# Weight tiles split, loaded and multiplied in an explicit order of quarters, with the own-row quarters inside a wide tile

## The chip, the cores and the metric

One Trainium2 chip, eight cores, one launch. Every core runs the same program on its own inputs, without talking to the others. The metric is the device time of the slowest core in microseconds (us). Before the change it is 1032.0 us, the median of 3 runs (1031.83 to 1033.15).

## What is computed

One layer of a hybrid encoder. A prompt of 512 tokens and a sample of 32 tokens (544 columns together), model width 2048, go through a common input projection into 8 attention heads and 8 mLSTM heads, then an output projection and an MLP. Cut to what matters here:

```python
xn = rms_norm(x, p['norm1_w'])
aq, ak, av, mq, mk, mv, mo, mi, mf = split_in(xn @ p['w_in'])
# q, k: per-head rms_norm; attention over chunks; mq, mk: causal conv + SiLU
# ig, lf from mi, mf (the gates): cumulated sums and running maxima over the tokens
(C1, n1, m1), h = mlstm_prompt((C0, n0, m0), qh, kh, vh, ig, lf)
x = x + jnp.concatenate([att, ml], axis=-1) @ p['w_out']
hn = rms_norm(x, p['norm2_w'])
x = x + jnp.square(jax.nn.relu(hn @ p['w_up'])) @ p['w_down']
```

Everything is float32. The kernel gets this precision out of three faster passes: each operand is split in a high part (a copy rounded to a shorter mantissa, made by ScalarE) and a low part (the rest, a subtraction on VectorE), and TensorE multiplies high by high, high by low and low by high.

## The kernel before, in words

**Who does what.** Every core computes keys, values and the mLSTM key and value of all 8 heads for all 544 tokens ("wide" tiles: MK, K_, MV, V_), and the queries and output gates only for its own rows of tokens ("own-row" tiles: MQ, Q_, MO, 96 rows with padding). Then it does the output projection and the MLP for its own rows.

**Stage A, the input projection.** A weight tile is 128 x 2048 floats, 1 MB. `STREAM` lists the tiles: first the gate tile (entry 0, only 40 columns wide per chunk of 128 features, 320 KB), then per head the four wide tiles. The own-row tiles work on four heads at once and stand behind a wide tile of heads 0, 2 and 3: four of them (16 quarters) behind each of K_, MV and V_ of head 0 (`FIRST_AT`), two of them (8 quarters) behind each of MK, K_ and MV of heads 2 and 3 (`SECOND_AT`). Every tile is cut in four quarters of 512 columns. For each quarter ScalarE writes `w_hi` (L838) and VectorE `w_lo` (L1152); there are four places for them, so the split of quarter s+4 waits until TensorE has done quarter s (`quarter_done`). A wide quarter is 24 matmuls of 272 columns (L495), an own-row quarter 3 matmuls of 512 columns (L512).

**The order on each engine is written out by hand.** TensorE, ScalarE and VectorE each run one loop over `STREAM` and the quarters. In it, ScalarE and VectorE first issue `split(s + 4)` and then the other work that is attached to quarter q of tile (h, n): the wide bank of the tile before is evacuated, and the stages of the attention and the mLSTM of head h-1 follow. Since the split of s+4 waits for TensorE's quarter s, what is attached to quarter s runs when TensorE has finished it and is working on s+1 and later ones. As the engines take their instructions in order, attached work also holds back the next split. For head 0 the attached work on VectorE is: `gates` and the evacuation of MK at (K_, 1), `constants` at (K_, 2), `lambdas` and the evacuation of K_ at (MV, 0), `own_out` and `gate_scans` at (MV, 1). On ScalarE it is `norms` at (K_, 1), `log_sigmoid` at (K_, 2), `key_weights` at (MV, 2), which waits for the scans, and `own_rows` at (V_, 3). For later heads, `masked_max` (VectorE, L1336 and L1338) and `softmax` (ScalarE, L960) of the head before are attached to (K_, 2), `selection` (VectorE, L1352 to L1354) to (K_, 3).

**The start.** SyncE loads `x` in 8 pieces of two chunks, the gate tile behind the first, then the first wide tile. ScalarE loads all small constants `sm` and waits for them. For each of the 16 chunks ScalarE makes `x_hi` (L854) and VectorE `x_lo` (L1158), with the gate quarters between them; TensorE multiplies the gate tile as the chunks come. After that a second loop squares the chunks (ScalarE, L862), and sums the squares for the norm: even chunks on VectorE (L1174), odd ones on GpSimd (L427). The remaining quarters of the first wide tile are split in this loop.

**Loads.** Five raw buffers of 1 MB (`RING_A`); SyncE loads a tile when the one before it in the buffer has been split wholly.

**Stage B.** Output projection and MLP: 152 tiles of 1 MB, loaded into buffers of stage A as they come free at its end, split in halves (L1061, L1467) and multiplied (L736).

Of the kernel before, what the change touches and what calls it, by code (L numbers as in the profile page):

```python
# [57 lines left out]
FIRST_AT = {(0, K_): [(MQ, a) for a in range(PARTS)], (0, MV): [(Q_, a) for a in range(PARTS)],  # L58
            (0, V_): [(MO, a) for a in range(PARTS)]}
SECOND_AT = {(2, MK): [(MQ, 0), (MQ, 1)], (2, K_): [(MQ, 2), (MQ, 3)], (2, MV): [(Q_, 0), (Q_, 1)],  # L60
             (3, MK): [(Q_, 2), (Q_, 3)], (3, K_): [(MO, 0), (MO, 1)], (3, MV): [(MO, 2), (MO, 3)]}

STREAM = [None]
for _h in range(HEADS):
    for _n in WIDE:
        STREAM.append((_h, _n))
        STREAM += [(0, *_p) for _p in FIRST_AT.get((_h, _n), ())] + [(1, *_p) for _p in SECOND_AT.get((_h, _n), ())]
# [16 lines left out]

B_HALVES = 6
# [32 lines left out]
GATE_SPLITS = (0, 3, 6, 9)  # L118
KEY_SPLITS = (2, 4, 8, 12)
OWN_SPLIT = 13  # L120
AT_START = len(GATE_SPLITS) + 1 + len(KEY_SPLITS)


def outputs_at(p):

    return (V_, 0) if (p + 1, MV) in SECOND_AT else (MV, 3)


def build(nc, x_all, x_own, x_out, wgate, wcore, wmlp, smalls, masks, picks, c0_in, y_out, k_out, v_out, st_out, m_out, conv_out):
# [3 lines left out]
    with ctx:  # L133
# [107 lines left out]

        def own(h, n):

            return own_T[:, NARROW.index(n), h % PLACES, :]
# [25 lines left out]
        def own_of(h, n):  # L270
# [15 lines left out]
        def raw(j):
            s = raw_slot(j)
# [4 lines left out]
        LOADS, seen = [], [0] * RING_B  # L292
        for j_ in range(A_TILES + B_TILES):
            seen[raw_slot(j_)] += 16
            LOADS.append(seen[raw_slot(j_)])
# [4 lines left out]
        x_loaded = [sem(f"x_loaded{i}") for i in range(KT // 2)]  # L300
# [9 lines left out]
        x_hi_ready, x_lo_ready, x_sq, x_sum_even, x_sum_odd = (sem("x_hi_ready"), sem("x_lo_ready"), sem("x_sq"),  # L310
                                                               sem("x_sum_even"), sem("x_sum_odd"))
# [39 lines left out]
        def _(sp):  # L351
            def load(j):
                if j < A_TILES:
                    if j >= RING_A:
                        free(j - RING_A)
                    src = wcore[j - 1]
                else:
                    b = j - A_TILES
                    if b < RING_A:
                        free(j - RING_A)  # L360
                    elif b < RING_A + RING_M:

                        sp.wait_ge(quarter_done, 4 * (STREAM.index((1, MO, PARTS - 1)) + 1))
                    elif b < RING_B:

                        sp.wait_ge(quarter_done, 4 * (A_TILES - 1) + min(b - RING_A - RING_M + 1, 4))
                    elif b - RING_B < OUT_AT:

                        sp.wait_ge(direct_done, b - RING_B + 1)
                    else:  # L370

                        sp.wait_ge(b_lo_ready, 2 * (b - RING_B - OUT_AT + 1))
                    src = wcore[j - 1] if b < MLP_AT else wmlp[b - MLP_AT]
                if j == A_TILES + B_TILES - 1:

                    for g in range(4):
                        cols = slice(g * QUARTER, (g + 1) * QUARTER)
                        sp.dma_start(raw(j)[:, cols], src[:, cols]).then_inc(last_loaded[g], 16)
                    return
                sp.dma_start(raw(j), src).then_inc(raw_loaded[raw_slot(j)], 16)  # L380

            def free(j):

                sp.wait_ge(lo_ready, 4 * j + 4)

            for i in range(KT // 2):
                sp.dma_start(x_stage[:, 2 * i:2 * i + 2, :], x_all[:, 2 * i:2 * i + 2, :]).then_inc(x_loaded[i], 16)
                if i == 0:
                    sp.dma_start(raw(0)[:, 0:KT * GATE_W], wgate).then_inc(raw_loaded[0], 16)
            load(1)  # L390
            sp.dma_start(x_own_raw[:], x_own).then_inc(own_loaded, 16)
            for j in range(2, A_TILES + B_TILES):
                load(j)
# [6 lines left out]
        def _(pool):  # L400
# [77 lines left out]
        def _(pe):  # L478
            def wide_quarter(t, u, q):
# [5 lines left out]
                if q == 0 and u >= 2:  # L485

                    pe.wait_ge(wide_taken, u - 1)
# [1201 lines left out]
```

## Time and profile before

| what | value |
|---|---|
| median of 3 runs | 1032.0 us |
| span of the profiled execution, slowest core (core 1) | 1058.5 us |
| spans of cores 2, 3, 5, 6, 7 in it | 1029.3, 1026.5, 1029.4, 1027.8, 1026.3 us |
| TensorE busy on the slowest core | 97% |
| VectorE, ScalarE, GpSimd busy | 66%, 54%, 3% |
| loaded from memory | 226.88 MB |

In the profiled execution cores 0, 1 and 4 ran part of the time at a lower granted TensorE clock than the rest, which is why its span is longer than the timed runs; everything below is read on the cores 7, 3 and 5, whose spans fit the median. The page gives each engine's busy share, the span in 40 slices, and the chain of work that ended last; the timelines give single instructions with the idle time before them and what ended it. A TensorE matmul is shown longer than the distance to the next one, because they overlap: the pace is read from the starts.

### The profile page before, as it was taken

How to read it: one execution, taken by the hardware profiler on the slowest of the kernel's cores; microseconds unless marked ns; L12 is line 12 of the kernel's file. 1: busy time of each engine (PE TensorE's matmuls, PEld its weight loads, DVE VectorE, ACT ScalarE, POOL GpSimd, SP SyncE). 2: the span in 40 equal slices, each digit the busy share in tenths (PEclk: the TensorE clock that was granted, in tenths of full speed). 3: DMA queues.
4: the chain of work that ended last, by engine and by line, in shares of the span. 5: the costliest groups of instructions: out<-in, count | busy, mean ns of one | idle time of the engine just before them, and what ended most of it. 6: DMA issues, size and time to landing. Idle time of an engine off the chain costs nothing.

```text
span 1058.5 us, 14930 instructions; the slowest of 8 cores (1026.3 to 1058.5 us)
## 1 busy us (share of the span) xinstructions
PE 1022.5 (97%) x6020; PEld 850.0 (80%) x6020; DVE 702.7 (66%) x1062; ACT 576.8 (54%) x887; POOL 33.6 (3%) x62
## 2 busy tenths in 40 slices
PE   5899999999999999999999999999999999999897
PEld 4887899989989999999997787667777776766664
DVE  4867563665755545463635418889888998788785
ACT  5565542453544434242434317777777877676664
POOL 1410100000000000000000000000000000000000
PEclk9787888999999999999999759999999999999999
DMA  9564552245354222131318839999999999999993
GB/s 282 185 213 172 161 143 80 89 163 174 110 188 139 80 88 81 69 100 41 95 74 270 278 129 330 346 346 333 339 346 340 338 342 342 336 341 346 333 367 129
DMA packets 33573, 229.15 MB, mean 216 GB/s; under 512 B 4064, under 2 KB 4192, under 8 KB 6912
## 3 DMA queue, kind: packets, MB, share of 16 engines
q1 hardware_dynamic: 32112, 224.25, 62.1%
q0 software_dynamic: 1248, 3.74, 1.9%
q8 instruction: 47, 0.77, 0.3%
q14 instruction: 22, 0.18, 0.1%
q10 hardware_dynamic: 144, 0.22, 0.1%
HBM read 226.88 MB, written 1.30 MB: 216 GB/s over the span
## 4 chain that ended last, share of the span: by engine, by line
PE 78%; DMA 13%; DVE 5%; ACT 3%; issue 1%; ACTq 0%; DVEq 0%
PE psum L495 37%; PE psum L736 23%; DMA raw_a<-in_mlp 12%; PE psum L512 6%; PE psum L708 3%; PE psum L680 1%; DVE w_lo L1467 1%; DVE w_lo L1152 1%; PE psum L598 1%; PE psum L589 1%; PE psum L600 1%; PE psum L580 1%; DMA sm<-in_small 1%; PE psum L582 1%; PE psum L712 1%
## 5 line engine op out<-in xcount | busy, mean ns | idle before, releaser
L1152 DVE TENSOR_TENSOR w_lo<-raw_a,w_hi 128x512 fp32r<-128x512 f32 (+1 forms) x228 | 156.4, 694 | 193.8 <-ACT w_hi L838 190.0
L838 ACT ACTIVATE w_hi<-raw_a 128x512 fp32r<-128x512 f32 (+1 forms) x228 | 140.5, 623 | 234.7 <-PE psum L495 218.7
L495 PE MATMUL psum<-x_hi,w_hi 128*128 128x272 f32 (+1 forms) x1056 | 228.6, 299 | 15.8 <-DVE w_lo L1152 15.7
L495 PE MATMUL psum<-x_hi,w_lo 128*128 128x272 f32 (+1 forms) x1056 | 224.3, 295 | 0.0
L495 PE MATMUL psum<-x_lo,w_hi 128*128 128x272 f32 (+1 forms) x1056 | 223.9, 294 | 0.0
L495 PEld LDWEIGHTS psum<-x_hi,w_hi 128*128 128x128 f32 (+1 forms) x1056 | 171.4, 194 | 19.6 <-DVE w_lo L1152 16.2
L495 PEld LDWEIGHTS psum<-x_lo,w_hi 128*128 128x128 f32 (+1 forms) x1056 | 171.0, 194 | 0.6
L495 PEld LDWEIGHTS psum<-x_hi,w_lo 128*128 128x128 f32 (+1 forms) x1056 | 170.2, 194 | 0.6
L736 PE MATMUL psum<-b_first,mix_hi 128*96 128x512 f32 x216 | 68.9, 400 | 0.0
L1467 DVE TENSOR_TENSOR w_lo<-raw_a,w_hi 128x1024 fp32r<-128x1024 f32 x48 | 57.2, 1221 | 14.8 <-ACT w_hi L1061 14.2
L1467 DVE TENSOR_TENSOR b_first<-raw_x,b_first 128x1024 fp32r<-128x1024 f32 x48 | 57.3, 1222 | 11.7 <-ACT b_first L1061 11.1
L1467 DVE TENSOR_TENSOR w_lo<-raw_x,w_hi 128x1024 fp32r<-128x1024 f32 x48 | 57.1, 1220 | 4.7 <-ACT w_hi L1061 3.8
L1061 ACT ACTIVATE w_hi<-raw_x 128x1024 fp32r<-128x1024 f32 x48 | 49.4, 1055 | 13.2 <-PE psum L736 7.0
L1467 DVE TENSOR_TENSOR b_four<-raw_x,b_four 128x1024 fp32r<-128x1024 f32 x23 | 28.1, 1222 | 42.0 <-ACT b_four L1061 42.0
L736 PE MATMUL psum<-b_first,hid_hi 128*96 128x512 f32 x168 | 52.7, 394 | 1.8 <-DVE hid_lo L1521 1.1
L1061 ACT ACTIVATE w_hi<-raw_a 128x1024 fp32r<-128x1024 f32 x48 | 48.8, 1051 | 9.3 <-DMA raw_a<-in_mlp 4.6
L1061 ACT ACTIVATE b_first<-raw_x 128x1024 fp32r<-128x1024 f32 x48 | 49.0, 1051 | 8.6 <-PE psum L736 5.4
L736 PEld LDWEIGHTS psum<-b_first,mix_hi 128*96 128x96 f32 x216 | 35.0, 165 | 14.6 <-issue 0.2
L736 PE MATMUL psum<-w_hi,mix_hi 128*96 128x512 f32 x108 | 42.8, 397 | 0.4 <-DVE mix_lo L1504 0.4
L736 PE MATMUL psum<-b_first,mix_lo 128*96 128x512 f32 x108 | 43.1, 399 | 0.0
L512 PE MATMUL psum<-w_hi,mine_hi 128*96 128x512 f32 x96 | 40.8, 425 | 2.2 <-DVE w_lo L1152 2.1
L736 PE MATMUL psum<-w_hi,mix_lo 128*96 128x512 f32 x108 | 42.6, 394 | 0.0
(322 smaller groups left out, 1783.3 us busy)
## 6 DMA issues: line engine op xcount, KB each, us to landing
raw_a<-in_core SPq DMA_DIRECT2D x66, 1024.0 KB, 6.1
raw_x<-in_mlp SPq DMA_DIRECT2D x61, 1024.0 KB, 25.5
raw_a<-in_mlp SPq DMA_DIRECT2D x55, 1024.0 KB, 24.9
raw_x<-in_core SPq DMA_DIRECT2D x12, 1024.0 KB, 12.3
raw_m<-in_mlp SPq DMA_DIRECT2D x11, 1024.0 KB, 25.4
x_stage<-in_x SPq DMA_DIRECT2D x8, 544.0 KB, 11.8
raw_m<-in_core SPq DMA_DIRECT2D x2, 1024.0 KB, 7.4
rows<-gate_rows POOLq DMA_DIRECT2D x8, 144.0 KB, 5.9
```

The source lines that it names most:

```text
L495: last = nc.tensor.matmul(out[:, half, :], w[:, s % 4, i * m:(i + 1) * m], x[:, k, half * HB:(half + 1) * HB], start=k == 0 and n_ == 0, s ...
L512: last = nc.tensor.matmul(psum[0:W, 4, :], x[:, k, :], w[:, s % 4, :], start=k == 0 and n_ == 0, stop=k == KT - 1 and n_ == 2)
L580: nc.tensor.matmul(psum[:, 5, :], q_blk[:], k_T[:, 0:SEQ], start=True, stop=True)
L582: nc.tensor.matmul(psum[:, 6, c * W:(c + 1) * W], mk_T[:, c * P:(c + 1) * P], mq_T[:], start=True, stop=True)
L589: last = nc.tensor.matmul(psum[:, 7, c * W:(c + 1) * W], prob[:, c * P:(c + 1) * P], sel[:], start=True, stop=True)
L598: nc.tensor.matmul(psum[:, 6, W:2 * W], v_tok[:, c, :], aT[:, c, :], start=c == 0, stop=c == NCH - 1)
L708: last = nc.tensor.matmul(psum[:, bank, at:at + W], tile[:, o:o + P], sT[:, c, :], start=c == 0, stop=False)
L736: last = nc.tensor.matmul(out, x, b_half(part, half)[:, cols], start=start and n_ == 0, stop=stop and n_ == 2)
L838: nc.scalar.activation(w_hi[:, s % 4, 0:n_], raw(t)[:, q * n_:(q + 1) * n_], ACT.Copy).then_inc(hi_ready, 1)
L1061: nc.scalar.activation(b_half(0, half), raw(A_TILES + OUT_AT + i)[:, half % 2 * HALF:(half % 2 + 1) * HALF], ACT.Copy).then_inc(b_hi_ready, 1)
L1152: nc.vector.tensor_tensor(w_lo[:, s % 4, 0:n_], raw(t)[:, q * n_:(q + 1) * n_], w_hi[:, s % 4, 0:n_].bitcast(f32), ALU.subtract).then_inc( ...
L1467: nc.vector.tensor_tensor(b_half(1, half), raw(A_TILES + OUT_AT + i)[:, half % 2 * HALF:(half % 2 + 1) * HALF], b_half(0, half).bitcast(f3 ...
```

## The change

- **The order of the quarters is written out.** `weave()` builds `ORDER`, a list of (tile, quarter), and `AT`, its inverse. All engines, and the loads, walk through `ORDER`.
- **The gate tile and the first wide tile are interleaved** quarter by quarter, and on TensorE chunk by chunk (`first_quarter`): 6 matmuls of the gate and 6 of MK per chunk. The gate has a bank of its own.
- **Own-row quarters stand in two blocks inside a wide tile**: for head 0, eight after quarter 2 and eight after quarter 3; for heads 2 and 3, four and four. Before, all stood after quarter 3.
- **Loads are by quarter**: 256 KB each (2 KB per partition instead of 8 KB) into a ring of 20 quarters; one semaphore for two quarters. SyncE weaves the first eight quarters between the pieces of `x`, the first of which are single chunks.
- **The sums of squares are all on VectorE**, inside the loop that splits `x`; so are ScalarE's squares. GpSimd does none. The norm takes 2 matmuls instead of 4, and the own-row norm is done apart (`own_norm`), TensorE's at (K_, 3), ScalarE's at (MV, 0).
- **The norm weights are loaded first**, 16 KB by themselves, and ScalarE waits only for these at the start.
- **Work attached for head 0 moves**: VectorE `gates` to (K_, 2), the evacuation of MK to (K_, 3), `constants` to (MV, 0), `gate_scans` stays at (MV, 1), `lambdas` and the evacuation of K_ go to (MV, 2). ScalarE `log_sigmoid` goes to (K_, 3). For the later heads, what is attached to (K_, 2) and (K_, 3) stays there.

The core of the diff:

```diff
+OWN_IN = {(0, K_): (MQ, (0, 0, 8, 8)), (0, MV): (Q_, (0, 0, 8, 8)), (0, V_): (MO, (0, 0, 8, 8))}
+OWN_IN_SECOND = {(2, MK): (MQ, 0, (0, 0, 4, 4)), (2, K_): (MQ, 2, (0, 0, 4, 4)), (2, MV): (Q_, 0, (0, 0, 4, 4)),
+                 (3, MK): (Q_, 2, (0, 0, 4, 4)), (3, K_): (MO, 0, (0, 0, 4, 4)), (3, MV): (MO, 2, (0, 0, 4, 4))}
...
+            for q in range(4):
+                if t == 1:
+                    ORDER.append((0, q))
+                ORDER.append((t, q))
+                ORDER.extend(own[:counts[q]])
+                del own[:counts[q]]
...
+SPLIT_AT_X = {0: (0, 1), 3: (2, 3), 7: (4, 5), 11: (6, 7)}
+X_CHUNKS = ((0, 1), (1, 2)) + tuple((k, k + 2) for k in range(2, KT, 2))
...
+            def load_quarter(s):
+                t, q = ORDER[s]
+                if s >= RING_Q:
+                    sp.wait_ge(lo_ready, s - RING_Q + 1)
...
+                    sp.dma_start(raw_quarter(s), wproj[t - 1, q]).then_inc(quarter_loaded[s % RING_Q // 2], 16)
...
-            for k in range(3, KT, 2):
-                pool.wait_ge(x_sq, k + 1)
-                if k > 3:
-                    pool.wait_ge(x_sum_odd, (k - 3) // 2)
-                nc.gpsimd.tensor_tensor(x_stage[:, 1, :], x_stage[:, 1, :], x_stage[:, k, :], ALU.add).then_inc(x_sum_odd, 1)
...
+            def first_quarter(q):
+                pe.wait_ge(lo_ready, done(1, q))
+                for i in range(4):
+                    k = 4 * q + i
+                    pe.wait_ge(x_lo_ready, k + 1)
+                    for t, m in ((0, GATE_W), (1, P)):
+                        out, s = wide_bank(t) if t else gate_bank(), AT[t, q]
...
             def split(s):
...
+                act.wait_ge(quarter_loaded[s % RING_Q // 2], 32 * (s // RING_Q + 1))
                 if s >= 4:
                     act.wait_ge(quarter_done, s - 3)
...
+            act.dma_start(sm[:, 0:S_N2], smalls[:, 0:S_N2]).then_inc(norm1_loaded, 16)
+            act.dma_start(sm[:, S_N2:S_ALL], smalls[:, S_N2:S_ALL]).then_inc(smalls_loaded, 16)
...
+                dve.wait_ge(x_hi_ready, k + 1)
                 nc.vector.scalar_tensor_tensor(out=x_lo[:, k, :], ...)
+                for s in SPLIT_AT_X.get(k, ()):
+                    split(s)
+                if k > 1:
+                    add_squares(k - 1)
...
+            TAKE, TAKE_AT = {K_: MK, MV: K_, V_: MV}, {(0, K_): 3, (0, MV): 2}
+            for s, (t, q) in enumerate(ORDER):
+                if s + 4 >= AT_START:
+                    split(s + 4)
+                if t == 0 or len(STREAM[t]) == 3:
+                    continue
...
+                elif (n, q) == (K_, 2):
+                    gates()
+                elif (n, q) == (MV, 0):
+                    constants()
+                elif (n, q) == (MV, 1):
+                    gate_scans()
+                elif (n, q) == (MV, 2):
+                    lambdas()
```

## Rows read from the trace of the kernel before

**Rows 1.** Spans and mean granted clock of the cores.
```profile
core 5: 1029.4 us, clock 0.993
...
core 7: 1026.3 us, clock 0.995
```

**Rows 2.** Windows, core 7: us, busy (instructions) of PE, PEld, DVE, ACT, POOL, clock, DMA.
```profile
30.00:40.00 10.00, 5.27 (x40) 5.05 (x39) 9.86 (x7) 8.98 (x14) 9.28 (x6) 0.83 0.63 220
...
640.00:860.00 220.00, 218.68 (x974) 152.51 (x973) 195.54 (x192) 169.54 (x192) 0.00 (x0) 1.00 1.00 340
```

**Rows 3.** Timeline of TensorE, core 7: start us, us, what, [idle before <- what ended it].
```profile
8.17 0.68 PE L495 MATMUL psum<-x_hi,w_hi 128*40 128x272 f32 x2 [8.17 <-DVE w_lo L1152]
...
16.00 0.44 PE L495 MATMUL psum<-x_hi,w_hi 128*40 128x272 f32 x2
...
39.15 0.82 PE L495 MATMUL psum<-x_hi,w_hi 128*128 128x272 f32 x2 [4.73 <-DVE w_lo L1152]
...
43.38 0.41 PE L495 MATMUL psum<-x_hi,w_hi 128*128 128x272 f32 x2
...
50.16 1.99 PE L528 MATMUL psum<-x_stage,ones 128*128 128x272 f32 x8
```

**Rows 4.** The same timeline of TensorE on core 3.
```profile
8.21 0.67 PE L495 MATMUL psum<-x_hi,w_hi 128*40 128x272 f32 x2 [8.21 <-DVE w_lo L1152]
...
12.01 0.45 PE L495 MATMUL psum<-x_hi,w_hi 128*40 128x272 f32 x2 [0.86 <-DVE x_lo L1158]
```

**Rows 5.** Timeline of VectorE, core 7, in the first 30 us.
```profile
18.42 2.87 DVE L1158 SCALAR_TENSOR_TENSOR x_lo<-x_stage,sm,x_hi 128x544 fp32r<-128x544 f32 x4
...
26.03 0.73 DVE L1174 TENSOR_TENSOR x_stage<-x_stage 128x544 f32<-128x544 f32 x1 [0.95 <-ACT x_stage L862]
```

**Rows 6.** Timeline of GpSimd, core 7.
```profile
28.76 11.53 POOL L427 TENSOR_TENSOR x_stage<-x_stage 128x544 f32<-128x544 f32 x6 [0.17 <-ACT x_stage L862]
```

**Rows 7.** Timeline of ScalarE, core 7, in the first 30 us.
```profile
20.66 1.39 ACT L854 ACTIVATE x_hi<-x_stage,sm 128x544 fp32r<-128x544 f32 x2 [0.46 <-DMA x_stage<-in_x]
...
24.26 1.74 ACT L862 ACTIVATE x_stage<-x_stage 128x544 f32<-128x544 f32 x3
```

**Rows 8.** The chain that ended last, core 7: start us, us, what.
```profile
58.38 11.13 PE psum L512 x48
...
81.89 1.42 PE psum L512 x6
...
86.69 9.27 PE psum L512 x39
```

**Rows 9.** Timeline of VectorE, core 7, in K_ and MV of head 0.
```profile
54.57 0.72 DVE L1214 TENSOR_TENSOR gz<-rows,rstd 40x544 f32<-40x544 f32 x1 [2.80 <-ACT rstd_own L846]
...
56.65 0.28 DVE L1248 COPY mk_u<-sm 128x3 f32<-128x3 f32 x1
...
57.49 0.68 DVE L1152 TENSOR_TENSOR w_lo<-raw_a,w_hi 128x512 fp32r<-128x512 f32 x1
...
77.42 0.70 DVE L1223 SCALAR_TENSOR_TENSOR gl<-gb,gl 8x544 f32<-8x544 f32 x1
...
83.27 0.69 DVE L1152 TENSOR_TENSOR w_lo<-raw_a,w_hi 128x512 fp32r<-128x512 f32 x1
```

**Rows 10.** Timeline of ScalarE, core 7: the splits behind the key weights.
```profile
85.28 2.19 ACT L838 ACTIVATE w_hi<-raw_a 128x512 fp32r<-128x512 f32 x4
```

**Rows 11.** Window of core 3 around the same stall, columns as in rows 2.
```profile
80.00:90.00 10.00, 7.54 (x30) 4.96 (x29) 6.94 (x15) 5.98 (x12) 0.00 (x0) 0.83 0.30 106
```

**Rows 12.** The chain, core 7, in K_ of head 2 and the tiles behind it.
```profile
207.05 3.23 PE psum L495 x24
...
214.45 0.69 DVE w_lo L1152
...
216.37 3.03 PE psum L512 x12
219.39 6.01 PE psum L495 x48
```

More of the change, by code:

```diff
@@ L390, in _ @@
-            load(1)
+                sp.dma_start(raw(b), src).then_inc(raw_loaded[raw_slot(b)], 16)
+            loaded = 0
+            for i, (a, b) in enumerate(X_CHUNKS):
+                sp.dma_start(x_stage[:, a:b, :], x_all[:, a:b, :]).then_inc(x_loaded[i], 16)
+                if i % 2 == 0 and loaded < 8:
+                    load_quarter(loaded)
+                    load_quarter(loaded + 1)
+                    loaded += 2
+            load_quarter(loaded)
             sp.dma_start(x_own_raw[:], x_own).then_inc(own_loaded, 16)
-            for j in range(2, A_TILES + B_TILES):
-                load(j)
+            for s in range(loaded + 1, A_QUARTERS):
+                load_quarter(s)
@@ L394, in _ @@
+            for b in range(B_TILES):
+                load(b)
             for g in range(4):
@@ L478, in _ @@
         def _(pe):
+            def first_quarter(q):
[5 more added lines that the diff above has]
+                        out, s = wide_bank(t) if t else gate_bank(), AT[t, q]
+                        for n_, (w, x) in enumerate(((w_hi, x_hi), (w_hi, x_lo), (w_lo, x_hi))):
+                            for half in range(2):
+                                last = nc.tensor.matmul(out[:, half, :], w[:, s % 4, i * m:(i + 1) * m],
+                                                        x[:, k, half * HB:(half + 1) * HB],
+                                                        start=k == 0 and n_ == 0, stop=k == KT - 1 and n_ == 2)
+                        if i == 3:
+                            last.then_inc(quarter_done, 1)
             def wide_quarter(t, u, q):
-                s = 4 * t + q
-                m = P if t else GATE_W
-                out = wide_bank(u)[0:m]
-                if q == 0 and u >= 2:
+                s, out = AT[t, q], wide_bank(u)
+                if q == 0 and u > 2:
                     pe.wait_ge(wide_taken, u - 1)
@@ L523, in norms, with own_norm @@
                 pe.wait_ge(consts_ready, 1)
-                pe.wait_ge(x_sum_even, KT // 2 - 1)
-                pe.wait_ge(x_sum_odd, KT // 2 - 1)
+                pe.wait_ge(wide_taken, 1)
+                pe.wait_ge(x_sum, KT - 1)
                 for half in range(2):
-                    for i in range(2):
-                        nc.tensor.matmul(psum[:, 5 + half, 0:HB], ones[:], x_stage[:, i, half * HB:(half + 1) * HB],
-                                         start=i == 0, stop=i == 1)
+                    last = nc.tensor.matmul(psum[:, 5 + half, 0:HB], ones[:], x_stage[:, 0, half * HB:(half + 1) * HB],
+                                            start=True, stop=True)
+                last.then_inc(norm_done, 1)
+            def own_norm():
                 pe.wait_ge(own_sum, 1)
```

411 lines of the change are left out of this document (202 added, 209 removed).

## The prediction, made before the changed kernel was built

> **What bounds the kernel now.** I read the spans of the cores first. Core 7 takes 1026.3 us and core 5, the slowest with an undisturbed clock, 1029.4 us [rows 1]; the median of the timed runs is 1032.0 us, 2.6 us above core 5. I work on core 7, which shows the same pattern at an earlier start, make the sum of differences there, and apply it to core 5. The windows come next. From 640 to 860 us TensorE is busy for 218.68 of 220 us, and DMA is full at 340 GB/s [rows 2]. Stage B is thus bound twice, and its loads can't begin before stage A gives its buffers back: what stage A gains or loses moves the end one for one, and nothing in the change touches stage B. Stage A is TensorE-bound wherever side work is hidden. Its gaps stand at the start: from 30 to 40 us TensorE is busy for 5.27 us, at a clock of 0.83 [rows 2]. The timeline shows why. TensorE stops for 4.73 us until 39.15, waiting for a low part of VectorE, and runs at half clock until 43.38 [rows 3]. VectorE is meanwhile 9.86 us busy with 7 instructions, 1.4 us each [rows 2], although a sum alone takes 0.73 us [rows 5]: GpSimd does six sums in 11.53 us beside it [rows 6], and each slows the other. Another gap, of 2.7 us, lies in the own-row part behind MV: 9 matmuls of 0.23 us in the 4.8 us from 81.89 to 86.69 [rows 8].
>
> **Paces.** A wide quarter takes 6.01/2 = 3.01 us [rows 12], a matmul in it 0.125 us. An own-row quarter takes 11.13/16 = 0.70 us [rows 8]. A split takes 0.62 us on ScalarE and 0.69 us on VectorE, 1.38 us from TensorE's last matmul to the split's end. After TensorE's quarter s, the splits to s+3 are done, so side work is covered by the time of s+1 to s+3 and, while the split of s+4 goes ahead of it, of s+4. Wide quarters cover 3 us each, own-row quarters 0.7. That is what the blocks change: quarter 2 of a wide tile used to be followed by quarter 3, and is now followed by own-row quarters.
>
> **The start.** Before, MK ends when K_ begins, two quarters ahead of the norm: 50.16 - 6.02 = 44.14 us [rows 3]. After it, TensorE does gate and MK together, 192 matmuls x 0.125 = 24.1 us, as the chunks come. It starts at 8.17 us now [rows 3]. The changed start waits for less of `x` and of `sm`, but for one 512-column split more (1.3 us); no row shows the first landings apart, so I bound it by 6.5 and 9 us and take 8.0, next to the present one. The first stretch runs at half clock: 7.8 us long on core 7 (8.17 to 16.00), 3.8 us on core 3 (8.21 to 12.01) [rows 3, 4]. It costs half its length, 1.9 to 3.9 us; I take 2.4, as TensorE has more to do per chunk and pauses less. MK ends at 8.0 + 24.1 + 2.4 = 34.5 us: **-9.6 us**, bounds -11 to -7.5. The cover: VectorE has per four chunks four low parts at 0.72 us, four sums at 0.65 to 0.73 us and 0.9 us of splits, 6.4 to 6.7 us [rows 5], against 6.0 us of TensorE. It starts over 1 us earlier and gains 2 us in the slow stretch, so its 16 chunks (about 26 us from 6.8) end at 32 to 33 us, just as TensorE wants the last; if this cover is gone it costs 1 to 3 us. ScalarE has 0.70 + 0.58 us a chunk [rows 7], less. Of the loads, the last piece of `x` landed at 20.66 us [rows 7]; 1 MB of MK now stands ahead of it, 3.1 us at 340 GB/s [rows 2]: 23.8 us, wanted near 30.
>
> **K_ of head 0.** Before: 44.14 to 58.38 + 11.13 = 69.51 [rows 8], 25.4 us. The changed one has four wide quarters (12.0), sixteen own-row ones (11.1) and half of the norm matmuls (1.0 of 1.99 [rows 3]) plus 0.2: 24.3 us, and two new stalls. First, `gates` (56.65 - 54.57 = 2.08 us [rows 9]) now follows quarter 2. The next split ends 1.38 + 2.08 + 0.65 = 4.1 us after quarter 2, and the four own-row quarters that are ready last 2.8 us: stall 1.3. Second, after quarter 3 ScalarE has `log_sigmoid`, three functions of about 0.65 us (544 columns, as in [rows 7]), and VectorE the evacuation of MK (0.84 us [rows 9], beside it): 0.62 + 1.95 + 0.55 + 0.69 = 3.8 us against 2.9: stall 0.9. Together 26.5 us: **+1.1 us** (0 to 2). GpSimd's clearing of the scan rows, which the scans wait for, now waits for ScalarE's own-row norm at (MV, 0), and its turn comes two to three us ahead of the scans'; I cost it at 0, and if the clears are late the first stall of MV grows by as much.
>
> **MV of head 0.** It begins at T = 69.51. VectorE begins the scans at 77.42 and ends the split behind them at 83.96 [rows 9], T+7.9 and T+14.45. Before, quarters 2 and 3 both covered that: own-row work began at 81.89 and stopped for 2.7 us in all [rows 8]. Now quarter 2 ends at T+9.4 and three ready own-row quarters at T+11.5: stall 3.0. One quarter runs; the next split waits until ScalarE is through with the key weights at 85.28 [rows 10], so TensorE resumes at T+17.2 as before (86.69 [rows 8]): stall 2.0. The remaining 12 own-row quarters and quarter 3 make it T+28.6 against (86.69 + 9.27) - T = 26.45: **+2.2 us**. The clock: a pause of 4.73 us was followed by 4.2 us at half clock [rows 3], and even the shorter stalls here took core 3 to 0.83 [rows 11]. Two pauses of 5.0 us with 0.7 us of work between them should do as the first: half of 4.2, **+2.1 us** (0 to 2.1). V_ keeps its side work at quarters 0, 1 and 3, within cover: 0.
>
> **Heads 2 and 3.** `masked_max` and `softmax` stay at (K_, 2). In the chain before, quarter 2 ends at 210.28 and the split five quarters on ends at 215.14 [rows 12], 4.86 us later. Quarter 3 and two own-row quarters and more covered it but for 0.2 us (own-row work resumes at 216.37 [rows 12]). Now four own-row quarters of 2.78 us follow, and quarter 3 itself waits for that split: stall 2.1, **+1.9 us each, +3.7 for two** (2.5 to 4). In MK and MV of these heads nothing long is attached to quarter 2, and TensorE's own small work behind quarter 3 or 2 covers: 0. The rest of stage A is unchanged.
>
> **Loads.** 224 issues of 256 KB replace 56 of 1 MB. No row shows 256 KB pieces by themselves in this stage. An own-row stretch takes 20 quarters, 5.2 MB, in 26 us: 200 GB/s, against the 340 shown with large ones. I take 0, bounds 0 and the rival below.
>
> **Sum.** -9.6 + 1.1 + 2.2 + 2.1 + 3.7 = -0.5 us on a span of 1029.4: 1028.9, and with 2.6 us around it **1031.5 us**. The gain of the start is real and is given back in the new order.
>
> **Rivals.**
> *B, the clock holds and the start gains fully:* no loss behind MV (-2.1) and a start 0.9 better: 1028.5 us. For it speaks that core 7 kept its clock behind the present pauses of MV (39 matmuls in 9.27 us [rows 8]); against it, that the pauses double.
> *C, slower: the clock also falls behind each stall of K_ in heads 2 and 3.* Core 3 lost 0.17 x 10 us of full pace, 1.7 us [rows 11], by stalls of the same total. Twice 1.7: 1035 us. It decides when a lone pause of 2.1 us suffices on the slowest core; against it, core 7 kept its clock after 2.7 us.
> *D, slower: small loads.* At half of 340 GB/s, the last chunk lands near 36 us and each stretch of head 0 takes 31 us instead of 26 once the ring is used up: some +14 us, 1045. For it: rows of 2 KB; against it: `x` came in pieces of 4.3 KB rows at full rate.
> *E, VectorE is the bound of the start:* the loop takes 3 to 4 us more, 1035 us; the change then doesn't do what it says.
>
> The Trainium skill's page "DMA: Bandwidth & Descriptors", section "Anatomy of one DMA", has a fit of 2.0 us plus bytes over 436 GB/s for one transfer on the software path; by it a lone 256 KB load takes an estimated 2.6 us, and if such loads didn't overlap the kernel would be far slower than even D. The trace has no row of 256 KB loads in this stage that could settle it.
>
> **How the numbers follow.** Forecast 0.38, B 0.30, C 0.18, D 0.06, E 0.08. The forecast's own range is 1029.5 to 1033.5. 80% range: 1026.5 to 1036.5, from B's fast end to C's and E's slow ends. 0.2% (2.1 us) is about what a measurement can tell from no change. Faster: nearly all of B and a small part of the forecast, 0.33. Slower: D, most of C and E, 0.26. Same: 0.41.
>
> **What would show it.** MK's last matmul at 34 to 36 us with no idle ahead of it, and no GpSimd sums; a stall near 1.3 us in K_'s first block; stalls near 3.0 and 2.0 us in MV's first block and a clock below 1.0 there; two stalls near 2.1 us ahead of quarter 3 in K_ of heads 2 and 3. I am wrong if the order lets side work slip behind the blocks, if loads end idle times of ScalarE, or if TensorE waits for `x_lo` beyond the first chunks.

## The result, and the profile after

The changed kernel takes 1037.9 us. In three of its five runs cores of one die were held at a lower clock for long (the median of all five is 1057.6 us), and such runs are left out here and in every comparison below. The ratio to the kernel before is 1.0047, with a 95% interval of 1.0028 to 1.0066 (the plain ratio of the medians, 1037.9 to 1032.0, is 1.0057): it is slower by about half a per cent. Forecast were 1031.5 us and a range from 1026.5 to 1036.5.

The spans of three cores in the profiled execution, of 1037.94 us; [rows 1] are those of before:

```profile
core 3: 1036.1 us, clock 0.990
...
core 5: 1027.5 us, clock 0.996
...
core 7: 1035.6 us, clock 0.992
```

Core 7 is 9.3 us longer than before, core 5 is 1.9 us shorter. Of the 9.3 us stage A makes 6.1; the other 3.2 are in stage B, which took 429.8 us on this core before and 433.0 now. Over the cores stage B's length didn't change: its median was 430.9 us (429.2 to 437.6 on cores 2 to 7) and is 431.2 (428.9 to 433.1). What a single core gains or loses there is not put down to the change. The windows of core 7 (columns as in [rows 2]) show where TensorE was not at full pace:

```profile
30.00:40.00 10.00, 10.00 (x82) 9.82 (x81) 9.64 (x12) 7.25 (x10) 0.00 (x0) 1.00 1.02 314
70.00:80.00 10.00, 5.21 (x24) 3.44 (x23) 8.80 (x20) 5.26 (x10) 0.00 (x0) 0.87 0.37 97
210.00:220.00 10.00, 7.85 (x39) 6.50 (x37) 4.71 (x10) 5.12 (x10) 0.00 (x0) 0.83 0.53 133
290.00:300.00 10.00, 7.93 (x39) 6.80 (x40) 4.79 (x10) 5.63 (x11) 0.00 (x0) 0.83 0.51 138
640.00:860.00 220.00, 218.07 (x970) 151.74 (x969) 193.60 (x191) 166.54 (x189) 0.00 (x0) 1.00 1.00 340
```

The hole at 30 to 40 us is closed: 10.00 us busy against 5.27. In its place there are three later ones, each with a clock below 1.00. In the middle of stage B (last row) TensorE and the loads are as busy as before. TensorE's timeline names them, with the idle time in brackets:

```profile
9.06 0.67 PE L529 MATMUL psum<-x_hi,w_hi 128*40 128x272 f32 x2 [9.06 <-DVE w_lo L1214]
...
34.63 0.42 PE L546 MATMUL psum<-x_hi,w_hi 128*128 128x272 f32 x2
...
48.65 0.48 PE L562 MATMUL psum<-w_hi,mine_hi 128*96 128x512 f32 x1 [1.13 <-DVE w_lo L1214]
...
58.65 0.47 PE L562 MATMUL psum<-w_hi,mine_hi 128*96 128x512 f32 x1 [0.98 <-DVE w_lo L1214]
...
76.15 0.48 PE L562 MATMUL psum<-w_hi,mine_hi 128*96 128x512 f32 x1 [3.03 <-DVE w_lo L1214]
...
78.83 0.74 PE L562 MATMUL psum<-w_hi,mine_hi 128*96 128x512 f32 x1 [1.76 <-DVE w_lo L1214]
...
212.68 0.52 PE L546 MATMUL psum<-x_hi,w_hi 128*128 128x272 f32 x2 [2.15 <-DVE w_lo L1214]
...
265.82 0.47 PE L562 MATMUL psum<-w_hi,mine_hi 128*96 128x512 f32 x1 [0.91 <-DVE w_lo L1214]
...
267.06 0.47 PE L562 MATMUL psum<-w_hi,mine_hi 128*96 128x512 f32 x1 [0.30 <-DVE w_lo L1214]
...
292.07 0.53 PE L546 MATMUL psum<-x_hi,w_hi 128*128 128x272 f32 x2 [2.14 <-DVE w_lo L1214]
```

L546 is a wide quarter, L562 an own-row quarter. K_ of head 0 starts at 34.63 us, against 44.14 worked out from [rows 3]. Every pause that the blocks were to bring is there. The clock behind them shows in the pace: from 214.1 us on, pairs of wide matmuls start 0.45 us apart instead of 0.25, for 3.4 us by the clock record of the trace. I call that a half-clock stretch.

VectorE's timeline gives the cause of the pauses at 212.68 and 265.82:

```profile
208.52 0.69 DVE L1214 TENSOR_TENSOR w_lo<-raw_a,w_hi 128x512 fp32r<-128x512 f32 x1 [4.41 <-ACT w_hi L891]
209.13 0.69 DVE L1407 TENSOR_TENSOR prob<-psum,sm 128x512 f32<-128x512 f32 x1
209.85 0.69 DVE L1409 TENSOR_REDUCE neg_max<-prob 128x1 f32<-128x512 f32 x1
211.94 2.50 DVE L1214 TENSOR_TENSOR w_lo<-raw_a,w_hi 128x512 fp32r<-128x512 f32 x4 [1.40 <-ACT w_hi L891]
...
262.39 0.79 DVE L1373 SCALAR_TENSOR_TENSOR mk_T<-mk_T,silu_e 128x512 f32<-128x512 f32 x2 [2.51 <-ACT own_e L999]
...
265.09 0.68 DVE L1214 TENSOR_TENSOR w_lo<-raw_a,w_hi 128x512 fp32r<-128x512 f32 x1
```

Between two splits at 208.52 and 211.94 lie `masked_max` and the wait for ScalarE, which has `softmax` first (3.4 us); four own-row quarters of 0.7 us don't cover that. The split at 265.09 waited for `silu` (L1373) and `qk` (L1381 to L1390), attached to (V_, 3) of the head before; it came 1.0 us after the block had begun (264.06). In (2, MK), with the same block and the same side work, the split came at 184.71, 2.0 us ahead of the block (186.71), and there is no pause. Why the two differ by 3 us was not traced.

**The ledger by stage.** A head's time is read from one `mean_squares` (L611) to the next, the end of stage A from the first matmul of L790.

| core 7, us | before | after | difference |
|---|---|---|---|
| K_ of head 0 starts | 44.14 | 34.63 | -9.5 |
| K_ (to MV's start) | 25.2 | 26.9 | +1.7 |
| MV (to V_'s start) | 26.4 | 31.2 | +4.8 |
| head 1 | 49.0 | 49.6 | +0.6 |
| head 2 | 73.9 | 77.5 | +3.6 |
| head 3 | 74.0 | 79.0 | +5.0 |
| stage A ends | 596.5 | 602.6 | +6.1 |

On core 5 heads 2 and 3 take 75.9 and 77.5 us, and stage A ends 0.6 us later than before. It has the same pauses, but the clock fell only once, in MV. Each further fall costs 1.55 us: a head 2 with one takes 77.5 us, one without 75.9. Over the eight cores stage A ends between 598.6 and 603.1 us.

### The profile page after: what moved, and what is told of

It is laid out like the page before. It is cut to its first block, busy times and chain, and to the rows that moved or that the text cites. A ratio compares the mean times of both kernels' runs of the same rounds, so it can differ in the third digit from the quotient of the medians.

```text
span 1036.1 us, 15098 instructions; the slowest of 8 cores (1027.5 to 1036.1 us)
## 1 busy us (share of the span) xinstructions
PE 992.2 (96%) x6016; PEld 820.7 (79%) x6016; DVE 698.6 (67%) x1070; ACT 575.5 (56%) x887; POOL 21.2 (2%) x55
## 4 chain that ended last, share of the span: by engine, by line
PE 70%; DMA 17%; DVE 7%; ACT 3%; issue 2%; POOL 0%; SPq 0%; ACTq 0%; POOLq 0%
PE psum L546 32%; PE psum L790 21%; DMA raw_a<-in_mlp 16%; PE psum L562 5%; PE psum L529 3%; DVE b_first L1533 2%; PE psum L762 2%; PE psum L734 1%; DVE w_lo L1214 1%; ACT w_hi L891 1%; PE psum L632 1%; PE psum L650 1%; DVE mk_T L1349 1%; PE psum L641 1%; PE psum L652 1%
## 5 line engine op out<-in xcount | busy, mean ns | idle before, releaser
L1214 DVE TENSOR_TENSOR w_lo<-raw_a,w_hi 128x512 fp32r<-128x512 f32 (+1 forms) x228 | 152.4, 684 | 194.1 <-ACT w_hi L891 193.8
L546 PE MATMUL psum<-x_hi,w_hi 128*128 128x272 f32 x992 | 210.6, 294 | 4.3 <-DVE w_lo L1214 4.3
L546 PE MATMUL psum<-x_hi,w_lo 128*128 128x272 f32 x992 | 206.2, 289 | 0.0
L546 PE MATMUL psum<-x_lo,w_hi 128*128 128x272 f32 x992 | 206.0, 289 | 0.0
L546 PEld LDWEIGHTS psum<-x_hi,w_hi 128*128 128x128 f32 x992 | 158.2, 190 | 8.9 <-DVE w_lo L1214 5.2
L546 PEld LDWEIGHTS psum<-x_lo,w_hi 128*128 128x128 f32 x992 | 157.4, 190 | 0.0
L546 PEld LDWEIGHTS psum<-x_hi,w_lo 128*128 128x128 f32 x992 | 156.2, 190 | 0.0
L790 PE MATMUL psum<-b_first,mix_hi 128*96 128x512 f32 x216 | 67.9, 395 | 0.0
L790 PE MATMUL psum<-b_first,hid_hi 128*96 128x512 f32 x168 | 52.8, 395 | 3.8 <-DVE hid_lo L1587 1.9
L562 PE MATMUL psum<-w_hi,mine_hi 128*96 128x512 f32 x96 | 39.7, 413 | 8.1 <-DVE w_lo L1214 8.1
L790 PEld LDWEIGHTS psum<-b_first,mix_hi 128*96 128x96 f32 x216 | 34.4, 162 | 14.2
L790 PE MATMUL psum<-w_hi,mix_hi 128*96 128x512 f32 x108 | 43.4, 402 | 0.4 <-DVE mix_lo L1570 0.4
L790 PE MATMUL psum<-w_hi,mix_lo 128*96 128x512 f32 x108 | 43.2, 400 | 0.0
L790 PE MATMUL psum<-w_lo,mix_hi 128*96 128x512 f32 x108 | 43.1, 399 | 0.0
```

What stands on the lines that cost most here:

```text
L546: last = nc.tensor.matmul(out[:, half, :], w[:, s % 4, i * P:(i + 1) * P], x[:, k, half * HB:(half + 1) * HB], start=k == 0 and n_ == 0, s ...
L562: last = nc.tensor.matmul(psum[0:W, 4, :], x[:, k, :], w[:, s % 4, :], start=k == 0 and n_ == 0, stop=k == KT - 1 and n_ == 2)
L790: last = nc.tensor.matmul(out, x, b_half(part, half)[:, cols], start=start and n_ == 0, stop=stop and n_ == 2)
L1214: nc.vector.tensor_tensor(w_lo[:, s % 4, 0:n_], raw_quarter(s)[:, 0:n_], w_hi[:, s % 4, 0:n_].bitcast(f32), ALU.subtract).then_inc(lo_read ...
```

## The experiments

The first four kernels ran on one chip, the next six on another, the last on a third. The times of chips differ, so each ratio is to the kernel before on the same chip. What separates the theories best is the end of stage A, which agrees within 1 to 3 us among the cores of a run whose clock kept up (4.5 in the changed kernel, whose cores differ in their falls). It comes from the one profiled execution of each kernel.

### The blocks undone, all or by part

```diff
-OWN_IN = {(0, K_): (MQ, (0, 0, 8, 8)), ...          # head 0
+OWN_IN = {(0, K_): (MQ, (0, 0, 0, 16)), ...
-OWN_IN_SECOND = {(2, MK): (MQ, 0, (0, 0, 4, 4)), ... # heads 2 and 3
+OWN_IN_SECOND = {(2, MK): (MQ, 0, (0, 0, 0, 8)), ...
```

Both edits:

> The changed kernel, but every own-row block stands behind quarter 3 again (16 in head 0, 8 in heads 2 and 3); the early start, the quarter loads and the attachments stay. Theory 1 (the start's 9.5 us are real, and the blocks give them back): K_ of head 0 keeps one stall of 0.9 us behind log_sigmoid (+0.6 against before), MV takes 26.5 us as before, heads 2 and 3 take 73.9 and 74.1 us: -9.5 + 0.6 = about 9 us less than before, 1023 to 1025. Theory 2 (the clock falls a fixed number of times in a run whatever the stalls are): heads 2 and 3 still lose 1.7 us each somewhere and MV 2: 1028 to 1030. Theory 3 (quarter loads or the load order cost it): 1034 to 1037.

The second edit alone:

> The changed kernel, with only the own-row blocks of heads 2 and 3 back behind quarter 3. Theory 1: both 2.1 us stalls, the two small ones in (3, MK) and the half-clock stretches behind them go together, 3.6 + 5.0 = 8.6 us on core 7 and 5.5 us on core 5; the slowest core ends near 1028, time 1029 to 1031. Theory 2 (clock falls only move): 1033 to 1034.

The first edit alone:

> The changed kernel, with only the own-row blocks of head 0 back behind quarter 3. Theory 1: K_ 26.9 to 25.9 us, MV 31.2 to 26.5, head 1 loses its 0.6 us: -6.4, time 1031 to 1032, while heads 2 and 3 keep their 2.1 us stalls with a half-clock stretch behind each. Theory 2: MV only gets its stalls back (3 us), the clock falls as often: 1033 to 1034.5.

Measured, with the medians of the cores whose mean clock kept above 0.985:

| kernel | stage A ends at | head 2, head 3 | span, median | ratio of time, 95% interval |
|---|---|---|---|---|
| before | 597.6 | 73.9, 74.0 | 1035.5 | 1 |
| changed | 602.2 | 75.9 to 77.5, 77.5 to 79.1 | (other chip) | 1.0047 (1.0028 to 1.0066) |
| all undone | 588.3 | 73.9, 73.8 | 1027.3 | 0.9974 (0.9946 to 1.0002) |
| heads 2, 3 undone | 594.3 | 73.9, 73.8 | 1029.7 | 1.0078 (1.0047 to 1.0109) |
| head 0 undone | 595.7 | 75.9 to 77.4, 77.5 to 79.1 | 1034.2 | 0.9985 (0.9968 to 1.0003) |

The stage A ends of before and changed are from their profiled executions on another chip. In stage A theory 1 holds: head 0's blocks cost 594.3 - 588.3 = 6.0 us, those of heads 2 and 3 595.7 - 588.3 = 7.4 us, together 13.4 against the 13.9 that the changed kernel stands behind the one with all undone, and 9.3 us of the start's gain is left there. Head 1 falls back to 49.0 us wherever head 0's blocks are undone. Theory 2 falls for these stretches: with the pauses of heads 2 and 3 every half-clock stretch in them goes. Theory 3 falls as well.

The time doesn't follow; of theory 1's three times only the one for head 0 undone (1031 to 1032 us, a ratio of 0.999 to 1.000) lies in the measured interval. The spans of ordinary cores fall by 8.2 us with all undone, the time by 0.26%, which is not clear of none; and the kernel with heads 2 and 3 undone is slower than the one before on its chip (1.0078), although its stage A ends 3.3 us earlier. (The changed kernel itself was not run on this chip, so what undoing its blocks gains in time, other than in stage A, is not shown.) The spans of two cores of the profiled run with all undone show why:

```profile
core 1: 1021.2 us, clock 0.997
...
core 7: 1038.3 us, clock 0.979
```

One core of eight was held at half clock (1.2 of 2.4 GHz) for 37.5 us by the trace's clock record, at the end of stage A (in other executions once for 34.1 and once for 20.5 us), and the time is that of the slowest. None of my theories had that. Such a core has a mean clock of 0.973 to 0.983 in most cases. For the executions that were not profiled only the mean is known, and a core counts as held below when it is under 0.985.

### The tuned start

`norms` one quarter earlier, `gates`, `log_sigmoid`, `constants` and the own-row norm with it, and the scans from (MV, 1) to (MV, 0), on top of all blocks undone:

```diff
-                elif (n, q) == (K_, 2):
+                elif (n, q) == (K_, 1):
                     gates()
...
-                elif (n, q) == (MV, 1):
+                elif (n, q) == (MV, 0):
                     gate_scans()
```

> As the first of these four, with the side work of head 0 one or more quarters earlier: norm behind (K_, 0), own-row norm and gates behind (K_, 1), log_sigmoid and the constants behind (K_, 2), scans behind (MV, 0) instead of (MV, 1), evacuation of K_ behind (MV, 1). Theory 1 with the rule that quarter s+1 to s+3 cover side work: the 0.9 us of log_sigmoid go, and MV's pauses fall from 2.7 us to 0.7: 3 us less than the first, 1020 to 1022. Rival: the 9 us cover of scans and evacuation (8.8 us) doesn't hold and key_weights holds ScalarE back as before: MV gains nothing, 1023 to 1024.

Stage A ends at 584.6 us, 3.7 before the version it builds on (3 expected), and MV has no pause at all; that version had two, 0.72 and 1.73 us. The median of ordinary spans is 1023.3 us, 12.2 less than before. The ratio is 0.9958 (0.9937 to 0.9980): in 9 of 10 runs at least one core had a clock near 0.980 and a span of about 1034 us.

### One pause put back

In the kernel with the tuned start, (3, K_) alone gets its block back:

```diff
-                 ..., (3, K_): (MO, 0, (0, 0, 0, 8)), ...
+                 ..., (3, K_): (MO, 0, (0, 0, 4, 4)), ...
```

> As the kernel with the tuned start, but with one of the blocks of the change put back, in (3, K_): a lone 2.1 us pause of TensorE near 280 us. Theory 1 (the 37.5 us stretches at half clock near the end of stage A, which single cores showed in the kernels that keep TensorE busy without a break, need an unbroken run; a pause in the middle takes them away for 2.1 us plus at most 1.6 us of half clock): no core of an undisturbed run has a mean clock below 0.985, and the time is 0.990 of the kernel before's. Theory 2 (they come from the earlier start or by chance, the pause does nothing): 2 or 3 of 8 cores in a run show 0.979, ratio 0.997 to 0.999.

0.9867 (0.9796 to 0.9937): 1025.3 us, with one core of 48 held. Theory 1 looked right. But the chip was another one, so both kernels ran once more, side by side on this second chip:

> The kernel with the tuned start and no block inside a wide tile, once more, beside the next one on the same chip. Theory 1 (without a pause in the middle of stage A the 37.5 us stretch at half clock at the head of the sample's value products comes on single cores often): 2 or 3 of 8 cores per run at a mean clock of 0.98, ratio 0.995. Theory 2 (how often it comes is a matter of the chip, not of the pause): as often here as in the next one.

> The kernel with the tuned start and one block in (3, K_), a 2.1 us pause, once more. Theory 1: at most one core in 50 at a mean clock of 0.98; ratio 0.987 to 0.990, better than the one before although its stage A is 1.6 to 3.2 us longer. Theory 2: as many cores at 0.98 as in the kernel without the pause, and a time some 2 us above it.

0.9946 (0.9902 to 0.9990) without the pause and 0.9944 (0.9900 to 0.9988) with it. On this chip 9 of 48 cores were held without the pause and 9 of 144 with it (both runs of that kernel together). Five further runs of the kernel without the pause stand outside the 48, each with four or five cores near 0.98 or below, so 9 of 48 is low rather than high. With the pause the stretch came less often and didn't go away; theory 1's "one core in 50" is missed, theory 2's "as often" as well. The pause isn't what decides, either: the kernel before has no such pause in heads 2 to 7, and none of its 208 cores on the first chip was held. It costs its own 2 us in stage A (586.4 against 584.4, and 1.5 more where the clock falls behind it), and in time the two come out alike.

Where the stretch begins is the same in all kernels. TensorE on core 5 of the kernel without the pause, held, and then on core 4, not held; the same sixteen matmuls take 3.54 and 2.02 us:

```profile
565.40 3.54 PE L762 MATMUL psum<-sT,raw_a 128*128 128x96 f32 x16 [0.55 <-ACT sT L1136]
```

```profile
568.08 2.02 PE L762 MATMUL psum<-sT,raw_a 128*128 128x96 f32 x16
```

and the windows of core 5 around it:

```profile
550.00:565.00 15.00, 14.28 (x90) 9.89 (x88) 6.90 (x16) 3.81 (x10) 0.00 (x0) 1.00 1.00 342
565.00:600.00 35.00, 34.60 (x145) 31.86 (x146) 6.38 (x9) 5.71 (x10) 0.53 (x1) 0.51 0.42 136
```

It is the sample's value products, 16 matmuls of 96 columns a head (L762). They take 19 us at full clock and some 34 on a core that is held through them. On every held core of the profiled runs compared here the clock falls within 0.6 us of their first matmul: at 570.6 us with all blocks undone, at 575.2 and 577.2 with heads 2 and 3 undone, at 565.5 to 566.5 with the tuned start, at 568.7 to 569.2 with the pause, and once in the kernel before, on core 1 of its profiled run (595.4 us). So the place goes with a step of the program, and not with a time since the last long pause. Every core, held or not, pauses for 0.55 us just ahead of that step. What tips a core there is open; no run varied that step.

### A block behind another quarter

The changed kernel, with the first block of (2, K_) and (3, K_) one quarter earlier:

```diff
-                 ..., (2, K_): (MQ, 2, (0, 0, 4, 4)), ...
+                 ..., (2, K_): (MQ, 2, (0, 4, 0, 4)), ...
```

> The changed kernel, but in (2, K_) and (3, K_) the first block of four own-row quarters stands behind quarter 1 instead of quarter 2. masked_max and softmax behind quarter 2 are then followed by quarter 3 again. Theory 1 (what counts is what stands behind the quarter with the side work, not that there are blocks): the 2.1 us pauses and the half-clock stretches behind them go; head 2 takes 73.9 us, head 3 75.0 (two pauses of 1.2 us together stay in (3, MK)). Theory 2 (blocks inside a wide tile cost by themselves, by transfers or bank turns): both heads stay at 76 to 79 us.

Head 2 takes 73.9 us and head 3 75.8 (0.8 above what was expected: the two pauses in (3, MK), 0.90 and 0.30, stayed, and two of 0.3 us came in (3, K_)). No core had a half-clock stretch in either head, and stage A ends at 596.0 us against 602.2 of the changed kernel. The pause at quarter 3 of (2, K_), core 5, and the window it is in:

```profile
217.43 0.49 PE L546 MATMUL psum<-x_hi,w_hi 128*128 128x272 f32 x2 [0.33 <-DVE w_lo L1214]
```

```profile
200.00:220.00 20.00, 19.67 (x131) 16.85 (x130) 10.57 (x21) 10.56 (x23) 0.00 (x0) 1.00 0.64 175
```

0.33 us in place of 2.15, with the same number of own-row quarters inside the tile. What costs is that short quarters stand behind the quarter with the side work; that tiles are interleaved costs nothing that shows in head 2, which takes 73.9 us as in the kernel before. Theory 2 falls.

### Pauses of graded length

Does a lone pause of 2 us tip the clock? VectorE repeats an evacuation in heads 4 to 7 of the kernel with the tuned start:

```diff
+                    for i in range({3: 10, 4: 11, 5: 12, 6: 13}.get(h, 0) if n == V_ else 0):
+                        link(nc.vector.tensor_tensor(two(OUTS[n][:]), src, two(rstd[:]), ALU.mult))
```

> As the kernel with the tuned start, but VectorE's evacuation of V_ (same result) is repeated 10, 11, 12 and 13 times more behind (MK, 0) of heads 4, 5, 6 and 7, 0.75 us each, so that TensorE pauses once in each, by about 0.6, 1.3, 2.1 and 2.8 us. Theory 1 (a lone pause of about 2 us is enough for the clock to fall behind it on most cores): no half-clock stretch in head 4, some from head 6 on, on nearly all cores in head 7. Theory 2 (the falls in heads 2 and 3 had to do with the own-row work around them): none in any of the four heads. With Theory 1 the heads take 55.7 us plus pause plus 1.6 us where it falls. No core has a stretch of 37.5 us.

I had mis-sized them, taking the evacuation to start behind quarter 0 of MK, whereas VectorE comes to it 11 us into the tile. The pauses were 6 to 7.4 us on core 3 (4.5 to 7.4 over all cores), and with each of the four the clock was at half for 3.4 to 10.2 us on all eight cores. Stretches of 37.5 or 41 us came as well on six cores, at the end of stage A, which theory 1 had excluded; the time of this kernel is not compared. With 1, 2, 3 and 4 repeats:

> As the kernel with the tuned start, with VectorE's evacuation of V_ repeated 1, 2, 3 and 4 times more in heads 4 to 7 (the first try with 10 to 13 gave pauses of 6 to 7.4 us). Each repeat takes 0.75 us and nothing covers it: pauses of about 0.6, 1.3, 2.1 and 2.8 us. Theory 1 (a lone pause of about 2 us tips the clock on some cores, a shorter one doesn't): no half-clock stretch behind the first, few behind the second, some of 3.4 us behind the third, and on nearly all cores behind the fourth. Theory 2: none before the fourth.

TensorE, core 0:

```profile
328.55 0.30 PE L623 MATMUL psum<-ident,v_T 128*128 128x128 f32 x1 [0.56 <-issue]
...
440.70 0.30 PE L623 MATMUL psum<-ident,v_T 128*128 128x128 f32 x1 [0.58 <-issue]
...
497.92 0.30 PE L623 MATMUL psum<-ident,v_T 128*128 128x128 f32 x1 [1.33 <-issue]
```

Three pauses of up to 1.33 us on eight cores in place of four of up to 2.8, and no half-clock stretch in heads 4 to 7. As no pause came near 2 us, the two theories stay undecided here; the pauses in heads 2 and 3 tell more. Behind a pause of 2.13 to 2.15 us in head 2 or 3 the clock fell in 25 of 48 cases: 11 of 16 in the changed kernel, 7 of 16 with head 0 undone, 7 of 16 with the single pause. It isn't always the same cores: of the kernel with the single pause, cores 0, 1 and 3 fell in one execution and 1, 4, 5 and 7 in the other. So 2.1 us lies where it turns; for a single pause nothing was measured between 1.3 and 2.1. Two pauses close together do it with less: in MV of head 0, where all blocks or those of head 0 are undone, pauses of 0.72 and 1.74 us with 2 us of work between them were followed by a fall on 10 of 16 cores.

### The sums on GpSimd again

The tuned start, with the squares of the odd chunks added by GpSimd as in the kernel before:

```diff
+            for k in range(3, KT, 2):
+                pool.wait_ge(x_sq, k + 1)
...
+                nc.gpsimd.tensor_tensor(x_stage[:, 1, :], x_stage[:, 1, :], x_stage[:, k, :], ALU.add).then_inc(x_sum_odd, 1)
```

> As the kernel with the tuned start (no blocks), but GpSimd adds the squares of the odd chunks again, as in the kernel before; gate and MK stay together. Theory 1 (a sum on GpSimd slows every VectorE instruction beside it, from 0.72 to about 1.3 us, and GpSimd takes 1.9 us a sum): VectorE loses more than the eight sums (5.7 us) that it is spared, MK ends 1 to 4 us later than 34.5 us or the norm's matmuls, two quarters' time less away, wait 3 us or more for the last sum. Theory 2 (the gain of the start comes from gate and MK together alone): MK ends at 34 to 35 us and the wait ahead of the norm stays at 0.8 us or falls.

The groups of core 7 up to 46 us (the third row is the tuned start's, on the same core), one low part with the sum of GpSimd beside it (lines of two timelines), and TensorE's wait ahead of the norm on core 3:

```profile
L1255 DVE SCALAR_TENSOR_TENSOR x_lo<-x_stage,sm,x_hi 128x544 fp32r<-128x544 f32 x16 | 17.6, 1110 | 8.6 <-ACT x_hi L921 8.6
...
L473 POOL TENSOR_TENSOR x_stage<-x_stage 128x544 f32<-128x544 f32 x7 | 11.4, 1631 | 21.3 <-ACT x_stage L913 21.3
```

```profile
L1245 DVE SCALAR_TENSOR_TENSOR x_lo<-x_stage,sm,x_hi 128x544 fp32r<-128x544 f32 x16 | 12.6, 787 | 8.6 <-ACT x_hi L913 8.6
```

```profile
15.23 1.65 POOL L473 TENSOR_TENSOR x_stage<-x_stage 128x544 f32<-128x544 f32 x1 [10.45 <-ACT x_stage L913]
...
15.81 1.64 DVE L1255 SCALAR_TENSOR_TENSOR x_lo<-x_stage,sm,x_hi 128x544 fp32r<-128x544 f32 x1 [0.17 <-ACT x_hi L921]
```

```profile
43.01 2.07 PE L585 MATMUL psum<-x_stage,ones 128*128 128x272 f32 x8 [2.76 <-issue]
```

A low part takes 1110 ns in the mean, against 787 with all sums on VectorE. On core 3 MK ends at 37.1 us against 34.8, the wait ahead of the norm is 2.76 us against 0.81, and the first `mean_squares` comes at 123.5 us against 118.3. Of these 5.2 us, 0.9 are the norm's own, as this edit also brings back its 4 matmuls (2.07 us against 1.16). Theory 1 holds, although the wait stayed under its 3 us: taking GpSimd out of the start is worth some 4 us by itself. The rest of the start's gain comes with the other edits of the start, which no run took apart. The Trainium skill's page "SBUF — State Buffer", section "SBUF: two separate sides", says that a VectorE instruction with two SBUF inputs and a GpSimd one that reads SBUF exclude each other for their whole length. The rows agree: the low part that began at 15.81 us, beside a sum of GpSimd, ended 0.57 us after the sum did (16.88), and alone it takes 0.79.

## Why the prediction was wrong

**Right, by its steps.** The start: MK was to end at 34.5 us and ended at 34.6 (-9.5 against -9.6), though by luck: TensorE began at 9.06 us, not 8.0, and lost less to the slow first stretch, and the two misses cancel. The pauses of K_ in head 0: 1.3 and 0.9 forecast, 1.13 and 0.98 measured. Those of MV: 3.0 and 2.0 forecast, 3.03 and 1.76 measured, with half clock behind them on all eight cores, so rival B falls. So does E, as MK ended on time with VectorE making all the sums. The pause in K_ of heads 2 and 3: 2.1 forecast, 2.15 and 2.14 measured. V_ unchanged, at 25.3 us. The loads: 256 KB pieces came at 314 GB/s between 30 and 40 us, in 3.9 us from issue to landing by the profile's page. V_ is one of the stretches that rival D wanted at 31 us instead of 26, and of ScalarE's waits for its splits on core 7 one of 1.6 us was for a load, so rival D falls. The fit of the Trainium skill's page "DMA: Bandwidth & Descriptors", section "Anatomy of one DMA", is for one transfer on the software path and gives an estimated 2.6 us for a lone load of that size; these, issued by SyncE and overlapping, took 1.3 us longer.

**Failed: the clock in heads 2 and 3.** The term "stall 2.1, +1.9 each" took the pause alone. The clock fell behind 11 of the 16, at 1.55 us each; a core with both, as core 7, loses 3.1 us. That was rival C, to which I gave 0.18 because core 7 had kept its clock through 2.7 us of pauses before. That one core said little: in the trace of before, behind the same pauses of MV, the clock fell on cores 3 and 4 (0.91 between 80 and 100 us) and kept on 2, 5, 6 and 7. In the same place, under the same pause, about half of the cores fall. Of the eight cores four had both falls, and a cost that hits half of the cores has to be charged in full. Rival C's 1035 us was too low as well, by the two steps that follow.

**Failed: "In MK and MV of these heads nothing long is attached to quarter 2", put at 0.** True of quarter 2, but `silu` and `qk` of (V_, 3) and the evacuation of V_ at (MK, 0) are still queued on VectorE when the first block of (3, MK) asks for its splits: two pauses, 1.2 us. I looked only at the side work of the block's own tile.

**Failed: "The rest of stage A is unchanged".** Head 1 lost 0.6 us. (V_, 3) of head 0 used to be followed by 16 own-row quarters, 11 us; now by 8. GpSimd's chain from `own_rows` to `work_ready` now ends too late for the squares of head 0. Its timeline, and the wait of ScalarE's squares for it:

```profile
115.91 0.50 POOL L483 DMA_DIRECT2D out_m<-gm_end  x1
121.13 0.21 POOL L487 MEMSET mv_tok<- 128x129 f32 x1 [4.72 <-DMA out_m<-gm_end]
...
122.61 0.21 POOL L492 MEMSET q_blk<- 128x128 f32 x1
```

```profile
122.94 0.66 ACT L979 ACTIVATE sq<-k_T 128x544 f32<-128x544 f32 x1 [0.45 <-POOL q_blk L492]
```

The cores bear it out. On cores 4 and 5 the squares don't wait, and head 1 takes 49.1 us; on core 7 they wait 0.45 us and it takes 49.6, on core 0 1.14 us and it takes 50.3. In the kernel before the chain was 6 us early (119.05 against 125.50 us), and with head 0's blocks undone no core waits and head 1 is back at 49.0. The length of the chain varies by core with the landing that GpSimd waits for (4.72 us here, 4.09 on core 5, 5.39 on core 0).

**Sizes.** K_ +1.7 against +1.1, MV with its clock +4.8 against +2.2 and +2.1. A small part of the miss of K_ is that its end before was put at 69.51 us, where MV begins at 69.35. Together on core 7: -9.5 + 1.7 + 4.8 + 0.6 + 3.6 + 5.0 = +6.2 (the row shows +6.1), where the sum had -0.5. Of the missing 6.6 us the clock in heads 2 and 3 makes 3.1, (3, MK) 1.2, the terms of K_ and MV in head 0 1.1, head 1 0.6, and the pauses of K_ in heads 2 and 3 0.6 (4.3 against 3.7). On core 5, where I applied the sum, the end of stage A moved by +0.6: there it was off by 1.1. That choice was a mistake too: the time is that of the slowest core, and the falls of the clock decide which one it is.

**Failed: "what stage A gains or loses moves the end one for one", for a single core.** It holds for the median of the cores, but stage B alone differs by several us from core to core and run to run. Core 4, which I had set aside before as running at a lower clock, is an example: its mean clock was 0.992 (core 5: 0.993), its stage A ended at 598.1 us with the others, and its span of 1035.6 us came from a stage B of 437.6. So core 5 was not the slowest undisturbed core, and the 2.6 us on top of it is no fixed addition. That +6.2 on the 1032.0 us of before would give 1038.2, next to the 1037.9 measured, is in part luck: the slowest core now is core 3, with 5.8 us more in stage A and 3.9 more in stage B.

## What to carry to other kernels

Ahead of side work that holds back the splits, count what stands behind it in time, not in quarters: a block of short quarters belongs behind a quarter to which nothing is attached, and the queue of the tile before counts as well. A pause that isn't covered costs its length and, once it comes near the length at which the clock falls on some cores, half of a half-clock stretch more; with eight cores charge that in full. And where a kernel's time is that of its slowest core, look at the distribution over cores: the version with the shortest stage A (13 us less than before) gained only 0.4 to 0.5%, because in 14 of its 16 runs at least one core was held. In one of the two others it took 1021.3 us.

Two versions beat the kernel before on the same chip, and so the changed one, which doesn't: the tuned start (0.9958 and 0.9946), and the tuned start with one pause (0.9867 and 0.9944), whose twelve later runs all lay between 1025.1 and 1036.5 us.

## What the runs showed of the hardware

- A half-clock stretch of 37.5 us, in the middle of a run whose other cores are at full clock. It puts the end of stage A 14 to 17 us later on that core, and the medians of held and ordinary spans lie 10 to 16 us apart. By the mean clock it held 10 of 80 cores with all blocks undone, 15 of 40 with heads 2 and 3 undone, 19 of 80 and 9 of 48 with the tuned start, and 9 of 144 with one pause; none of 208 in the kernel before on the first of these chips (2 of 112 on the second, neighbours in one run, at 0.966 and 0.967), and none of 64 with head 0 undone. Both of those that kept free of it on that chip end stage A latest.
- Cores whose neighbour was held had a shorter stage B. Without the pause, cores 5 and 6 were held; their neighbours 4 and 7 took 427 us from the start of stage B to the end, cores 0 to 3 433 to 440 us. When the kernel with the pause ran again, cores 1 and 4 were held; their neighbours 0 and 5 took 427 us, the four others that weren't held 430 to 435. Spans of the run without the pause:

```profile
core 4: 1011.5 us, clock 0.999
core 5: 1031.9 us, clock 0.981
core 6: 1031.2 us, clock 0.980
core 7: 1011.6 us, clock 0.999
```

  Stage B is bound by loads, and a neighbour that comes 16 us later seems to leave more of the memory's rate to the other; this is argued from the lengths, not tested.
